# The attention function of a hybrid decoder step: its loop over two groups of heads run as a loop on each engine instead of written out

**Profiler page.** One profiled execution on the slowest core, in us unless ns is written; L12 is line 12 of the kernel. 1 busy time (PEld: TensorE's weight loads), 2 busy tenths in 40 slices (PEclk: granted clock), 3 DMA queues, 4 the chain that ended last, 5 costly groups with the idle time before them and its releaser, 6 DMA issues.

```text
span 2141.4 us, 38544 instructions
## 1 busy us (share of the span) xinstructions
PE 1980.2 (92%) x14335; PEld 1853.5 (87%) x14335; DVE 1160.4 (54%) x1771; ACT 648.1 (30%) x1178; POOL 218.4 (10%) x253
## 2 busy tenths in 40 slices
PE   7899999899899999979898998799999999999996
PEld 6797887787797888868798897799999999999986
DVE  4655545968767856876423856533322333233348
ACT  4444443134134123213401003444302322132224
POOL 1000000010110020020000101300000000100004
PEclk9999999999999999989999999899999999999999
DMA  4211103697976977887732310111111111111154
GB/s 129 60 41 40 40 26 122 215 319 258 316 243 229 312 272 259 283 275 245 255 97 94 105 49 11 40 43 45 49 49 47 42 48 43 51 45 49 43 142 131
DMA packets 151680, 276.47 MB, mean 129 GB/s; under 512 B 19041, under 2 KB 57950, under 8 KB 151542
## 3 DMA queue, kind: packets, MB, share of 16 engines
q1 hardware_dynamic: 115970, 175.26, 24.5%
q0 software_dynamic: 23232, 82.80, 12.8%
q10 hardware_dynamic: 12368, 16.88, 2.1%
HBM read 247.24 MB, written 27.72 MB: 128 GB/s over the span
## 4 chain that ended last, share of the span: by engine, by line
PE 43%; DVE 5%; DMA 1%; issue 1%; ACT 1%; DVEq 0%; SPq 0%; ACTq 0%
PE bank L121 39%; PE bank L1661 3%; DVE x_lo L1889 1%; DMA gated_raw<-gated_t_scratch 1%; DVE chunk_tmp L1818 1%; DVE chunk_tmp L1820 0%; DVE z L1886 0%; PE banks L1619 0%; DVE merged_hi L1822 0%; DVE moving_lo L1824 0%; DVE w_lo L1959 0%; DMA tail_raw<-in_w_down_dram 0%; DVE y L1935 0%; DMA z<-fox_t_scratch 0%; PE banks L1647 0%
## 5 line engine op out<-in xcount | busy, mean ns | idle before, releaser
L121 PE MATMUL bank<-x_hi,w_hi 128*128 128x344 f32 (+1 forms) x1944 | 638.5, 328 | 44.0 <-DVE x_lo L1889 15.7
L121 PE MATMUL bank<-x_lo,w_hi 128*128 128x344 f32 (+1 forms) x1944 | 628.4, 323 | 0.0
L121 PE MATMUL bank<-x_hi,w_lo 128*128 128x344 f32 (+1 forms) x1944 | 628.4, 323 | 0.0
L121 PEld LDWEIGHTS bank<-x_hi,w_hi 128*128 128x128 f32 (+1 forms) x1944 | 370.3, 190 | 61.2 <-issue 46.8
L121 PEld LDWEIGHTS bank<-x_lo,w_hi 128*128 128x128 f32 (+1 forms) x1944 | 369.9, 190 | 1.6
L121 PEld LDWEIGHTS bank<-x_hi,w_lo 128*128 128x128 f32 (+1 forms) x1944 | 369.6, 190 | 1.7
L97 ACT ACTIVATE w_hi<-w_raw 128x1024 fp32r<-128x1024 f32 (+3 forms) x139 | 142.0, 1022 | 464.7 <-PE bank L121 423.9
L121 PE MATMUL bank<-moving_hi,w_hi 128*128 128x344 f32 x744 | 227.0, 327 | 13.1 <-DVE moving_hi L1797 6.9
L121 PE MATMUL bank<-moving_lo,w_hi 128*128 128x344 f32 x744 | 237.6, 319 | 0.0
L104 DVE TENSOR_TENSOR w_lo<-w_raw,w_hi 128x1024 fp32r<-128x1024 f32 (+3 forms) x139 | 164.5, 1184 | 128.2 <-ACT w_hi L97 126.9
L121 PE MATMUL bank<-moving_hi,w_lo 128*128 128x344 f32 x648 | 208.1, 321 | 0.0
(11 more groups left out here) (276 smaller groups left out, 2780.2 us busy)
## 6 DMA issues: line engine op xcount, KB each, us to landing
cache_keys<-in_cache_k_dram SPq DMA_DIRECT2D x256, 256.0 KB, 4.8
cache_vals<-in_cache_v_dram SPq DMA_DIRECT2D x256, 256.0 KB, 5.2
w_raw<-in_w_in_dram POOLq DMA_DIRECT2D x52, 512.0 KB, 5.8
w_raw<-in_w_up_dram POOLq DMA_DIRECT2D x22, 512.0 KB, 4.5
w_raw<-in_w_gate_dram POOLq DMA_DIRECT2D x22, 512.0 KB, 4.5
tail_raw<-in_w_down_dram SPq DMA_DIRECT2D x22, 448.0 KB, 3.7
gate<-gate_t_scratch SPq DMA_DIRECT2D x15, 516.0 KB, 3.5
w_raw<-in_w_down_dram POOLq DMA_DIRECT2D x10, 448.0 KB, 4.2
```

Of the source, the lines that this page charges most:

```text
L121: mm = pe.matmul(g.bank[n][0:m, 0:TC], w[slot][:, k, 0:m], x[:, k, chunk(n)], start=(k == 0 and i == 0), stop=(k == kt - 1 and i == 2))
```

**Timings so far.**

| | before |
|---|---|
| median of 3 runs | 2144.72 us (2143.12 to 2145.52) |
| the profiled execution | 2143.12 us, span 2141.4 us |
| instructions recorded | 38,544 |
| PE busy | 1980.2 us (92%) |
| PE weight loads | 1853.5 us (87%) |
| DVE busy | 1160.4 us (54%) |
| ACT busy | 648.1 us (30%) |
| POOL busy | 218.4 us (10%) |
| mean granted TensorE clock | 0.972 of full speed |

**Reference program.**

```python
def fox_prompt(q, k, v, logf):          # 8 heads of 64, 1,024 positions, blocks of 128 queries
    ...
        s = jnp.einsum('bqhd,bkhd->bhqk', qi, k).astype(jnp.float32) * scale
        bias = ci.transpose(0, 2, 1)[..., None] - c_k      # c: cumulative sum of logf
        ...
        logits = jnp.where(kpos[None, :] <= qpos[:, None], s + bias, -jnp.inf)
        p = jax.nn.softmax(logits, axis=-1)
        return jnp.einsum('bhqk,bkhd->bqhd', p.astype(v.dtype), v)
```

**Patch.** In `fox`, the loop over `it` becomes a loop on each of the five engines. `it` is then a register: the values of the waits and the addresses that depend on it are worked out on the engines. The body, the loop over `u`, stays unrolled. Other functions are as before. In `wait_apart`, used by `load_weight`, the wait's value comes from a register wherever it isn't a plain integer.

```diff
             @block.gpsimd
             def _(pool):
-                for it in range(NIT):
+                with pool.Fori(0, NIT) as it:
                     for u in range(2):
...
             def _(sp):
                 for dst, src in ((causal, "causal"), (ident_b, "ident_b"), (sel_head, "sel_head")):
                     sp.dma_start(dst[:], c[src]).then_inc(const_land, 16)
-                for it in range(NIT):
+                with sp.Fori(0, NIT) as it:
                     for u in range(2):
                         pair = it * 2 + u
...
             @block.tensor
             def _(pe):
-                for it in range(NIT):
+                with pe.Fori(0, NIT) as it:
                     for u in range(2):
                         pair = it * 2 + u
...
                 act.nop().then_inc(fo_out, 2)
-                for it in range(NIT):
+                with act.Fori(0, NIT) as it:
                     for u in range(2):
                         pair = it * 2 + u
                         j0 = it * 6 + 1 + 3 * u
...
                 dve.wait_ge(const_land, 48)
-                for it in range(NIT):
+                with dve.Fori(0, NIT) as it:
                     for u in range(2):
                         pair = it * 2 + u
                         j0 = it * 6 + 1 + 3 * u
```

**Predicted.** In fox's softmax no engine is full: PE, DVE and ACT hand work to each other, two steps in flight. 64 steps at 0.2 us add 12.8 us to 2145 us, about 2157 us, range 2145 to 2182.

**Outcome.** New time over old: 1.0068, so slower.

| | before | after |
|---|---|---|
| median of 6 runs | 2144.98 us | 2159.10 us (2155.26 to 2162.72) |
| ratio, 95% interval | | 1.0068 (1.0057 to 1.0080) |
| the profiled execution | 2143.12 us, span 2141.4 us | 2155.08 us, span 2153.4 us |
| instructions recorded | 38,544 | 39,105 |
| mean granted TensorE clock | 0.972 | 0.966 |

The account below looks back on a forecast made before the run.

Parts of the forecast that it names:

- Step 1: Softmax of fox: a handoff with register waits costs 0.23 us more; 64 steps at 0.2 us each give 12.8 us.
- The rival that the prediction named: Waits in fox: values are worked out while the engine waits anyway, nothing exposed, time stays at 2145 us; chance of same 0.17.
- Step 2: Weight products of fox: PE has work queued, so the price of register waits should hide.
- Step 3: Jump back of fox's loop: at the one back edge per engine the price should hide too.
- Step 4: Softmax of fox: added gaps lower PE's granted clock, already 0.92 to 0.96; four stretches of some 41 us take 10% more.
- Step 5: End of fox: the next function's cache loads begin only behind it, so its gain or loss passes to the end unchanged.

**Why the time was right and the reason wrong.**

**The main cause.** The kernel slowed by 14 us (2144.98 to 2159.10 us, ratio 1.0068, 1.0057 to 1.0080), above all because TensorE (PE) jumps back once, at the end of a long loop body, when it has no work queued. The branch took 4.16 us; PE stood idle for 5.20 us there, where it had been idle for 0.69 us before, and the granted clock was 0.50 for the next six microseconds, which gave away another 2.8 us. The longer idle time, 4.5 us, and this make 7.3 us, most of the 8.2 us by which the attention function grew in the profiled execution (305.3 to 313.5 us). With TensorE's loop alone written out again, and the other four engines still looping, the ratio to the kernel before was 1.0002 (0.9988 to 1.0017). With TensorE's loop alone on the engine it was 1.0032 (1.0020 to 1.0044) on one chip, and on another 1.0046 (1.0028 to 1.0063) beside 1.0052 (1.0034 to 1.0071) for the whole change.

**Step 1: a handoff with register waits costs 0.23 us more, so the 64 softmax steps pay 0.2 us each, 12.8 us. Wrong, and this carried the sum.** The handoff from the row maximum to the exponential stayed at 0.03 us with register waits (188.75 to 188.78 us). From the second pair's first matmul to the start of its last group of value products the kernel took 72.57 us before (128.51 to 201.08) and 72.42 us after (128.24 to 200.66): sixteen softmax steps and three weight products with register values, and nothing lost. The 0.26 us was read from a handoff in another function, in which the reader's address is also taken from a register and other waits stand between; it was a price of that handoff, and which part of it is the register's was never measured. The rival that the prediction named (values worked out while the engine stands waiting anyway, nothing exposed) is borne out inside the steps as far as nothing was exposed; when the values are worked out was not measured. Only where PE has run dry does a trace of the price show: it was idle for 0.88 us instead of 0.69 us between the first and the second pair, and for 0.69 us again with its own loop written out.

**Step 2: in the products the price hides, because PE has work queued. Right.** The stretch of 72.42 us holds the second pair's three weight products, with PE's waits on register values, and is no longer than before.

**Step 3: the one jump back per engine hides too. Wrong for PE; this is the term that was put at nothing.** The branches that jump back in the loops of the last function took about 0.21 us on PE, and matmuls queued ahead covered them. In the attention function the jump comes right behind a wait for DVE's last result, with nothing queued, and the body is longer: 1,094 matmuls and as many weight loads, 2,188 recorded instructions, against 288 in the loops of two weight products. With two thirds of its product matmuls left out, the body has 806 matmuls and 806 loads, 1,612; the wait ahead of the jump is the same, and the jump took 0.231 us in the one execution of that kernel. With the full body it took 4.16, 3.77, 4.02 and 4.34 us in four executions. So the length of the body decides, and the border lies between 1,612 and 2,188 recorded matmuls and loads (register work and waits come on top). The step that was left out was to count PE's body.

The Trainium skill, page "Runtime: NRT & Kernel Launch", section "Instruction fetch mechanics", says that instructions come in blocks of 256, that PE's instruction memory holds 2,048 of them, and that a taken branch to a target outside the current window of two pages waits for a fetch. The two body lengths, 1,612 and 2,188, lie on either side of 2,048. The short jump, 0.231 us over 1,612 instructions, goes back further than two blocks of 256, and there the measurement decides. That the 4 us are such a fetch is an explanation that no run here shows: one packet of an instruction queue moved inside the stall, between 204 and 205 us, but one also moved in the kernel before, between 206 and 207 us, without a stall.

**Step 4: lower clock as the worse case. Right in kind, wrong in place.** The prediction feared small gaps in the softmax; the clock fell behind the one long idle time. Five extra fills on DVE that held PE for 6.57 us at the same border, in a kernel without any loop, brought the same picture: clock 0.50 for six microseconds, and a third pair of 78.87 us, against 79.27 us with the change and 75.45 us before. In the softmax of that pair the clock did fall too, to 0.64 and 0.79 in two stretches of six microseconds where it had been 0.72 and 1.00; but the held kernel, with no loop in this function, had 0.63 and 0.80 there. So this part is a follow-up cost of the idle time and not of register waits. Its size varies: after idle times of 5.06 and 5.45 us in two other executions the clock was 0.74 in the next six microseconds, which gave away 1.6 us and not 2.8. The upper end of the range, 2182 us, does not follow from this case either: 10% of four stretches of 41 us is 16.4 us, which on top of 2157 is about 2173 us. The Trainium skill, page "TensorE: Matmul & The Clock Gate", part 1, says that the clock has two levels set by how busy TensorE has been; the rows agree, with 0.50 behind the stall and 0.99 in the six microseconds after that.

**Step 5: what the attention function loses passes to the end unchanged. Not settled.** The function grew by 8.2, 8.1 and 7.9 us in three executions with the whole change or PE's loop alone, and by 10.1 us in a fourth; the medians of the whole time differ by 14.1 and 12.4 us for the whole change and by 7.2 and 10.0 us for PE's loop alone. The rest of the program, from the first matmul behind the function to the end, took 1783.3 us before and, in six executions of changed and partly changed kernels with all their work, 1782.2 to 1787.5 us, in no order with the loops. What the 4 to 6 us between 8.2 us and the medians are was not found; a small cost of the other engines' loops, up to the 0.17% of the interval, isn't excluded.

So the time, 2157 us foretold and 2159 us measured, came out right by luck. A cost of 12.8 us spread over the steps isn't there. A jump that was put at nothing costs about 7 us with its clock, and the rest of the 14 us has no cause shown.

**What to carry to other kernels.**

Before a written-out loop is rolled up on an engine, count the instructions in the body and look at what the engine has queued when it jumps: here a jump over 2,188 recorded instructions with an empty queue took 3.8 to 4.3 us, and the lowered clock behind it cost 1.6 to 2.8 us more, while one over 1,612 took 0.23 us. Register values in the waits cost nothing that could be seen in the steps. A price read from one handoff holds for handoffs of the same make only; look in the same trace for one that has the suspected feature and nothing else.

**What the runs showed of the hardware that was not expected.**

- A jump back on PE took about 0.2 us over up to 1,612 recorded matmuls and loads and about 4 us over 2,188; on ACT, DVE, POOL and SP, with bodies of some 175 recorded operations at most, it took at most 0.07 us.
- ACT has one table load more with the loop, 1.28 us long, at 203.41 us, right behind its jump back. It lay inside PE's stall, and with PE written out the ratio (1.0002) shows no cost of it.
